# Two experts side by side on TensorE's columns, with whole-row down matrices and whole-row adds

## What was changed

Two experts (a pair) are computed at once: one on the lower, one on the upper 64 columns of TensorE, each over the whole width of its matrix. The order of loads and products becomes: gate of both experts of pair p, down of both of pair p-1, up of both of pair p; only the last pair's down matrices are used one after the other. Down matrices are loaded as one whole row per partition (16 KB in the first stage, 8 KB in the second) instead of two pieces of half that. The results of a pair are added as 128 whole rows in one indirect DMA instead of two of 128 half rows, except for the last pair. The hidden values (`gb`, `hb`, `hTb`) have one buffer instead of two, `yb` two whole-row buffers instead of four half-row ones. The extra blocks compute as before.

```diff
-            for e in range(NE + 1):
-                order += [("a", e)] * (e < NE) + [("d", e - 1)] * (e > 0) + [("b", e)] * (e < NE)
+            for p in range(NP + 1):
+                for kind, q in (("a", p), ("d", p - 1), ("b", p)):
+                    if 0 <= q < NP:
+                        order += [(kind, 2 * q), (kind, 2 * q + 1)]
...
+            done = 2 * (e // 2) + 2 if kind == "d" else e // 2 + 1
+            sp.wait_ge(S(name), since(name) + done)
...
+        def pair_up(bank, xT, views, ff, k0, k1):
+            for k in range(k0, k1):
+                for h in range(2):
+                    last = nc.tensor.matmul(ps[64 * h:64 * h + 64, bank, 0:ff], xT[:, k, 64 * h:64 * h + 64],
+                                            views[h][:, k * ff:k * ff + ff], start=k == 0, stop=k == KD - 1)
+            return last
...
+        def pair_down(n, downs, ff):
+            for c in range(ff // P):
+                for h in range(2):
+                    last = nc.tensor.matmul(ps[64 * h:64 * h + 64, 6 + n, :], hTb[:, c, 64 * h:64 * h + 64],
+                                            by_rows(downs[h])[:, c, n * 512:n * 512 + 512], start=c == 0,
+                                            stop=c == ff // P - 1)
+            return last
...
+                gates_ = landed_pair("a", p)
+                n("xready", p + 1)
+                if p:
+                    n("silu", p)
+                pair_up(0, xT, gates_, ff, 0, KD // 2)
+                if p:
+                    n("hready", p)
...
+                    turn_h(hb[:, 0:ff], ff // P).then_inc(S(f"hturned{m}"), 1)
+                pair_up(0, xT, gates_, ff, KD // 2, KD).then_inc(S(f"upa{m}"), 1)
...
+                if p + 1 < NP:
+                    turn(p + 1)
+                if q >= 0:
+                    downs = landed_pair("d", q)
+                    n("hTready", q + 1)
...
+                    for hf in range(2):
+                        pair_down(hf, downs, ff).then_inc(S(f"ysum{m}"), 1)
+                linears = landed_pair("b", p)
+                pair_up(1, xT, linears, ff, 0, KD).then_inc(S(f"up{m}"), 1)
...
+            for h in range(2):
+                unit_landed(pe, m, ff, ("d", NE - 2 + h))
+                n("hTready", NP)
+                n("yready", NE - 2)
+                last_down(h, unit_view(ff, UNIT_AT["d", NE - 2 + h]), ff).then_inc(S(f"ysum{m}"), 1)
...
-                add_rows(pool, m, rowdst[:, expert(e):expert(e) + 1], yb[:, e % 4, :]).then_inc(S(f"yadd{m}_{e % NG}"), 16)
...
+                pool.indirect_dma_start(out=acc(m), out_offset=bass.IndirectOffsetOnAxis(ap=rowtok[:, q:q + 1], axis=0),
+                                        in_=yb[:, q % 2, :], in_offset=None, bounds_check=SEQ - 1, oob_is_err=False,
+                                        compute_op=ALU.add).then_inc(S(name), 16)
...
             if kind == "d":
-                return wc[0, e].rearrange("(h i c) n -> i h (c n)", h=2, c=ff // 2 // P)
+                return wc[0, e].rearrange("(i c) n -> i (c n)", c=ff // P)
```

More of the change, by code:

```diff
@@ L33 @@
 OVER_MAX = NOV - 1
-NROWTOK = NE // 2 + NOV
+NP = NE // 2
+NROWTOK = NP + NOV
 FF1 = 512
@@ L86, in split_two_pi @@
     return c1, c2, TWO_PI - c1 - c2
+YADDED = (16 * (NP // 2), 16 * (NP // 2 + 1))
 def shared_semaphores():
@@ L142, in shared_semaphores @@
     shared["wr9_in"] = ("wr6_in", 16)
-    for g in range(NG):
-        shared[f"yadd9_{g}"] = (f"yadd6_{g}", 16 * EG)
+    for g in range(2):
+        shared[f"yadd9_{g}"] = (f"yadd6_{g}", YADDED[g])
     for what, family, first, n in (("lt", "sp_exp", 3, T), ("lsum", "k_done", 4, T), ("rowtok", "sp_ang", 1, 1),
@@ L148, in shared_semaphores @@
         shared[f"{what}9"] = (family, first + n)
-    for what, n in (("upa", NE), ("up", NE), ("silu", NE), ("hready", NE), ("hturned", NE), ("hTready", NE), ("ysum", NE),
-                    ("yready", NE), ("xturned", NE // 2), ("xready", NE // 2)):
+    for what, n in (("upa", NP), ("up", NP), ("silu", NP), ("hready", NP), ("hturned", NP), ("hTready", NP), ("ysum", NE),
+                    ("yready", NE), ("xturned", NP), ("xready", NP)):
         shared[f"{what}9"] = (f"{what}6", n)
@@ L1770, in late_dve @@
                 L(dve.tensor_copy(cnt[:, 0, :], ps[:, 5, 0:NE]))
-                L(dve.tensor_scalar(rowdst[:, 0:NE], ps[:, 6, 0:NE], 2.0, col("row_half"), ALU.mult, ALU.add))
+                L(dve.tensor_scalar(rowdst[:, 0:2], ps[:, 6, 0:NE].rearrange("p (v u) -> p v u", u=EG)[:, 2:4, EG - 1], 2.0,
+                                    col("row_half"), ALU.mult, ALU.add))
                 dve.wait_ge(S(f"gexp{m}"), since(f"gexp{m}") + 2)
@@ L1849, in build @@
         xTb = work[:, 4 * D:6 * D].rearrange("p (a k s) -> p a k s", a=2, k=KD)
[L1850 to L1853, removed]
+        yb = work[:, 6 * D:8 * D].rearrange("p (a n) -> p a n", a=2)
+        gb = work[:, 8 * D:8 * D + 512]
+        hb = work[:, 8 * D + 512:9 * D]
+        hTb = work[:, 9 * D:9 * D + 512].rearrange("p (c s) -> p c s", s=P)
         turned_x = ps[:, 2:4, :].rearrange("p a (b s) -> p (a b) s", s=P)
@@ L1915, in unit_eaten, with by_chunk, last_down @@
             name = {"a": f"upa{m}", "b": f"up{m}", "d": f"ysum{m}"}[kind]
-            sp.wait_ge(S(name), since(name) + e + 1)
+            done = 2 * (e // 2) + 2 if kind == "d" else e // 2 + 1
+            sp.wait_ge(S(name), since(name) + done)
         def by_rows(view):
             return view.rearrange("p (c n) -> p c n", n=D)
-        def by_chunk(v, ff):
-            return v.rearrange("p (i c) -> p c i", c=ff // 2 // P)
+        def by_chunk(v, n):
+            return v.rearrange("p (i c) -> p c i", c=n)
+        def pair_up(bank, xT, views, ff, k0, k1):
[11 more added lines that the diff above has]
+            return last
+        def last_down(h, down, ff):
+            for c in range(ff // P):
+                for hf in range(2):
+                    last = nc.tensor.matmul(ps[64 * hf:64 * hf + 64, 6 + h, :], hTb[:, c, 64 * h:64 * h + 64],
+                                            by_rows(down)[:, c, hf * 512:hf * 512 + 512], start=c == 0,
+                                            stop=c == ff // P - 1)
+            return last
         def turn_tile(src):
@@ L1941, in up_matmuls, with turn_h @@
             return last
-        def turn_h(bank, h, ff):
-            for c in range(ff // 2 // P):
-                last = nc.tensor.transpose(ps[:, bank, c * P:c * P + P], by_chunk(h, ff)[:, c, :], ident[:, :])
+        def turn_h(h, n):
+            for c in range(n):
+                last = nc.tensor.transpose(ps[:, 4, c * P:c * P + P], by_chunk(h, n)[:, c, :], ident[:, :])
             return last
@@ L1968, in turn, with landed_pair @@
                 turn_tile(xg[:, j % 4, :]).then_inc(S(f"xturned{m}"), 1)
+            def landed_pair(kind, p):
+                for e in (2 * p, 2 * p + 1):
+                    unit_landed(pe, m, ff, (kind, e))
+                return [unit_view(ff, UNIT_AT[kind, e]) for e in (2 * p, 2 * p + 1)]
             pe.sem_inc(S(f"over{m}_upsum"), 1)
@@ L1973, in moe_pe @@
             turn(0)
-            for i in range(NE + 1):
-                j = i - 1
-                if i == 8:
+            for p in range(NP):
+                q = p - 1
+                if p == 5:
                     late_pe(m)
-                if i == 12 and m == 6:
+                if p == 6 and m == 6:
                     for name in sorted(set(RECYCLED.values()) - {f"over6_{what}" for what in OVER_NAMES}):
                         pe.sem_clear(S(name))
[L1981 to L1995, removed]
-                    gates_pe(m)
[L1997 to L2002, removed]
-                        n("gslot", 1)
[L2004 to L2012, removed]
@@ new lines, in moe_pe @@
+                xT = xTb[:, p % 2, :, :]
+                gates_ = landed_pair("a", p)
[5 more added lines that the diff above has]
+                    n("hready", p)
+                    if p >= 2:
+                        n("hTready", p - 1)
+                    turn_h(hb[:, 0:ff], ff // P).then_inc(S(f"hturned{m}"), 1)
+                pair_up(0, xT, gates_, ff, KD // 2, KD).then_inc(S(f"upa{m}"), 1)
@@ new lines, in moe_pe @@
+                if p == 0:
+                    gates_pe(m)
+                if p + 1 < NP:
[3 more added lines that the diff above has]
+                    n("hTready", q + 1)
+                    if q == 0:
+                        n("gslot", 1)
+                    else:
+                        n("yready", 2 * q)
+                    for hf in range(2):
+                        pair_down(hf, downs, ff).then_inc(S(f"ysum{m}"), 1)
@@ new lines, in moe_pe @@
+                linears = landed_pair("b", p)
+                pair_up(1, xT, linears, ff, 0, KD).then_inc(S(f"up{m}"), 1)
+            n("hready", NP)
+            n("hTready", NP - 1)
+            turn_h(hb[:, 0:ff], ff // P).then_inc(S(f"hturned{m}"), 1)
+            for h in range(2):
```

(118 more changed lines are left out.)

5 lines of the change are left out of this document (removed).

## What the kernel has to compute

```python
def expert_block(args):
    xb, e = args
    return (jax.nn.silu(xb @ w1[e]) * (xb @ w3[e])) @ w2[e]

y_rows = lax.map(expert_block, (x_blocks, blk_e)).reshape(P, D)
y = jax.ops.segment_sum(y_rows * row_gate[:, None].astype(y_rows.dtype), row_tok, num_segments=T + 1)[:T]
```

## The kernel as it stood

| | us |
|---|---|
| median of 3 runs | 1780.92 |
| lowest and highest | 1778.34, 1784.96 |
| span of the profiled execution (its own time 1778.34) | 1778.3 |
| first expert stage, from the first gather to the last down product | 562 to 1038 |
| second expert stage, the same | 1515 to 1759 |

### Its profile

The page is one execution under the profiler, slowest core; times in us unless marked ns, Lnnn a source line. Parts: engine busy times, 40 slices in busy tenths (PEclk is TensorE's granted clock), DMA queues, the critical chain, the costliest instruction groups (busy, mean ns, idle before and its releaser), DMA issues.

```text
span 1778.3 us, 22884 instructions
## 1 busy us (share of the span) xinstructions
PE 1595.6 (90%) x9029; PEld 875.7 (49%) x9029; DVE 538.9 (30%) x1227; ACT 331.9 (19%) x710; POOL 391.3 (22%) x377
## 2 busy tenths in 40 slices
PE   7999999999998998877777759999999999899886
PEld 4445666444545554433343336444444445667553
DVE  3865554743324221010010022614400015321110
ACT  3002553212322000000000030413510003111111
POOL 0121442696201111111111110015201010233222
PEclk9999999999998999999999989999999999999999
DMA  8333111254557999999999977921042265999996
GB/s 311 104 119 131 48 48 60 74 205 156 196 233 262 404 413 418 414 420 418 417 421 418 412 223 225 268 95 48 1 81 61 95 252 205 346 397 398 400 402 234
DMA packets 103479, 437.16 MB, mean 246 GB/s; under 512 B 16248, under 2 KB 23960, under 8 KB 77136
## 3 DMA queue, kind: packets, MB, share of 16 engines
q1 hardware_dynamic: 75888, 387.12, 56.3%
q0 software_dynamic: 18320, 30.76, 6.4%
q10 hardware_dynamic: 9168, 17.84, 2.7%
HBM read 410.98 MB, written 40.65 MB: 254 GB/s over the span
## 4 chain that ended last, share of the span: by engine, by line
PE 62%; DMA 26%; DVE 4%; ACT 2%; issue 2%; POOL 2%; SPq 1%; ACTq 0%; POOLq 0%; DVEq 0%
PE ps L278 27%; DMA ring<-in_w 19%; PE ps L1938 9%; PE ps L1471 5%; DMA ring<-in_w_expert_up 4%; PE ps L1954 4%; PE ps L756 2%; PE ps L761 2%; PE ps L2463 2%; PE ps L1455 2%; DMA ring<-in_w_expert_down 1%; PE ps L811 1%; PE ps L844 1%; SPq L2135 1%; PE ps L2972 1%
## 5 line engine op out<-in xcount | busy, mean ns | idle before, releaser
L1938 PE MATMUL ps<-ring,work 128*64 128x256 f32 (+1 forms) x2784 | 254.0, 332 | 41.8 <-DMA ring<-in_w 29.2
L278 PE MATMUL ps<-kept,ring 128*128 128x512 f32 x592 | 256.1, 593 | 4.3 <-ACT kept L542 1.3
L1938 PEld LDWEIGHTS ps<-ring,work 128*64 128x64 f32 x2784 | 174.1, 138 | 126.9 <-DMA ring<-in_w 47.8
L278 PEld LDWEIGHTS ps<-kept,ring 128*128 128x128 f32 x592 | 111.8, 190 | 145.9 <-issue 142.0
L2066 DVE TENSOR_TENSOR work<-work,ps 128x256 f32<-128x256 f32 (+1 forms) x64 | 22.7, 354 | 500.7 <-PE ps L1938 500.7
L1954 PE MATMUL ps<-ring,work 128*64 128x512 f32 x536 | 127.4, 611 | 33.9 <-DMA ring<-in_w 25.0
L2107 POOL DMA_INDIRECT hres<-work,rowdst x33 | 51.7, 1567 | 404.9 <-ACT work L2032 390.3
L1938 PE MATMUL ps<-kept,work 128*64 128x256 f32 (+1 forms) x1280 | 115.9, 329 | 20.1 <-DMA kept<-in_w 14.3
L278 PE MATMUL ps<-ring,kept 128*128 128x512 f32 (+1 forms) x320 | 125.1, 550 | 0.6 <-PE ps L278 0.6
L1938 PEld LDWEIGHTS ps<-kept,work 128*64 128x64 f32 x1280 | 79.6, 137 | 59.8 <-DMA kept<-in_w 22.8
L2022 ACT ACTIVATE work<-ps 128x256 f32<-128x256 f32 (+1 forms) x64 | 21.1, 330 | 438.9 <-PE ps L1938 438.9
(11 more groups left out here) (476 smaller groups left out, 1970.8 us busy)
## 6 DMA issues: line engine op xcount, KB each, us to landing
ring<-in_w SPq DMA_DIRECT2D x65, 2048.0 KB, 42.1
kept<-in_w SPq DMA_DIRECT2D x28, 2048.0 KB, 42.6
ring<-in_w_in SPq DMA_DIRECT2D x13, 2048.0 KB, 14.4
ring<-in_w_expert_down SPq DMA_DIRECT2D x23, 1024.0 KB, 23.0
ring<-in_w_expert_gate SPq DMA_DIRECT2D x22, 1024.0 KB, 20.9
ring<-in_w_expert_up SPq DMA_DIRECT2D x22, 1024.0 KB, 23.2
kept<-in_w_expert_gate SPq DMA_DIRECT2D x10, 1024.0 KB, 23.3
kept<-in_w_expert_down SPq DMA_DIRECT2D x10, 1024.0 KB, 23.4
```

The lines of the kernel that those rows point to most:

```text
L278: last = nc.tensor.matmul(out_, l, r, start=i == 0, stop=i == len(pairs) - 1)
L1938: last = nc.tensor.matmul(dst[64 * hf:64 * hf + 64, :], xT[:, k, :], view[:, k * ff + hf * hw:k * ff + hf * hw + hw], start=k == 0, stop=k ...
```

## A guess before measuring

Both expert stages were taken as bound by their weight stream; 15 us less from transfers and 9 us more at the stage edges, net 6 us faster, gave 1774 us, 8 times in 10 between 1758 and 1790.

## On the chip

About level: a run takes 0.2% more time than it did.

| | before | after |
|---|---|---|
| median, us (8 runs each, taken together) | 1779.91 | 1783.78 |
| lowest and highest, us | 1778.34, 1784.96 | 1783.27, 1786.33 |
| span of the profiled execution, us | 1778.3 | 1781.4 |

The ratio is 1.002 (95% interval 1.001 to 1.0029): the change costs 1.8 to 5.2 us. One correction to the table ahead: the 1778.34 us put beside the span of before is the lowest time and not that of the profiled execution. In every run with both numbers a profiled execution's time lies 1.8 to 1.9 us above its span, which puts that of before at about 1780 us, the median.

What follows compares the result with a forecast made beforehand.

Steps and rivals of the forecast that it cites:

- the gain of the transfers: Both expert stages: fewer packets for the same bytes, from whole-row down matrices and whole-row adds, together 15 us less.
- Down matrices in whole rows: Weight queue: 4096 packets fewer out of each stage at 15 ns over 16 engines, 4 us less each.
- The 15 ns: Weight packets, 420 ns at 11.1 KB and 219 ns at 5.6 KB: a line leaves about 15 ns that size doesn't explain.
- Adds in whole rows: Indirect queue: 4096 rows become 2048 of double length; at most 10 us per stage, 3.5 us taken.
- The cost at the edges: Start and end of both expert stages: stream gaps and later products behind the last load, together 9 us more.
- The gap at the start of the first stage: A pair's matrices are freed together, so the stream runs dry there for some 3 us.
- The tail of the first stage: Behind the last load: up product 7.0 instead of 3.5 us, two down products after one turn; about 3 us later.
- The rival on the other side: Nine places freed in pairs starve the stream repeatedly; an idle microsecond per pair gives about 1797 us; slower by over 0.5%: 0.18.
- That TensorE's own work got cheaper: Both expert stages: side-by-side experts halve the number of matmuls and leave the columns; that lies off the path.

Runs made afterwards that it cites:

- the pairing alone: Kernel after with both transfer changes undone (two-piece down matrices, half-row adds), pairing and order kept: 1790.08 us, 1.0052 times the kernel before.
- the two with another order at the end: Kernel after with the last pair's up matrices ahead of the former pair's down matrices: 1782.54 us; with the first pair's up product first as well: 1781.16 us.

## Afterwards

### Why the prediction was right or wrong

The forecast was 6 us faster: 15 us gained by cheaper transfers, 9 us lost at the edges of the two expert stages. (From the 1780.92 us known then that is 1775 us, not the 1774 stated.) The kernel became 3.9 us slower by the medians (ratio 1.002, 1.001 to 1.0029). The direction was wrong. That the time still fell into the range of 1758 to 1790 us, and within 0.5% of before, which had the highest chance, is owed to the width of the two and not to the sum.

**The main cause.** Computing experts in pairs, with a pair's matrices waited for and freed together, costs more than larger transfers bring. With the pairing kept and both transfer changes undone the kernel took 1790.1 us, 1.0052 times the kernel before (1.0039 to 1.0066), which is 9.3 us; the transfers give back 5.7 of them (with an uncertainty of about 3). Pairing, the new order and the fewer buffers for hidden values and results came together in all runs and were not measured one by one.

**The step that failed** is the gain of the transfers: 15 us forecast, about 6 measured. Larger packets do speed up the stream, as forecast, but both terms were sized too high.

- Down matrices in whole rows, forecast 4 us a stage from 4096 fewer packets at 15 ns each. With only the down matrices back in two pieces the kernel was slower by 2.5 us in all (uncertain by 3). The weight stream shows some 11 ns a packet and 1.8 us in each of the two stretches watched, 380 and 180 us long. The 15 ns came from a line through two stages with different packet sizes, read in windows (640 to 1030 and 1500 to 1740 us) that reach beyond the stretches in which the stream is full. In 640 to 1020 and 1560 to 1740 us of the kernel before, a packet takes 423.6 ns at 11.2 KB (94.6% of 380 us for 13577 packets) and 217.3 ns at 5.6 KB (88.4% of 180 us for 11718), and the same line gives 11 ns. Packets of two sizes in the same stretch of that trace say so too: 312 ns for 8 KB and 613 for 16 KB in the first, 161 for 4 KB and 312 for 8 KB in the second, so two small ones take 10 to 11 ns more than one large one. The down matrices loaded ahead of the stage gain nothing in the full stream, which would take more off the forecast; that is argued, not tested.
- Adds in whole rows, forecast 3.5 us a stage. With only the adds back in half rows the kernel was slower by 1.2 us in all (uncertain by 2); the weight stream shows 1.2 us in 380 and 1.4 us in 180. Back in half rows, 1800 more indirect packets raise that queue's share from 5.9% to 6.4% of 380 us, 17 ns for each, where a third of the mean indirect packet, 25 to 28 ns, had been taken. The mean hid two kinds: of the 1800 packets 808 are of 8 bytes and take 9 ns each, while a half row of 2 KB takes 176 ns.

The Trainium skill, DMA: Bandwidth & Descriptors, section "Why small descriptors are slow (HBM only)", names as fixed costs about 3 cycles on an internal bus for a packet and 32 bytes of metadata for a DMA operation. With the 850 MHz and about 27 GiB/s per engine of the same page that is an estimate of some 4.6 ns. The stream and the packets of two sizes show 10 to 11 ns here, more than this estimate; the 2.5 us by the times would be 5 ns for each of 8192 packets, but their uncertainty spans both.

**The cost at the edges** was forecast at 9 us and measured at 9.3, but the closeness is in part luck, as it isn't all where it was put. For the pairing alone the traces show 10.2 us: 5.2 in the first stage (6 forecast), 3.0 in the second (3 forecast), and 2.0 between the two, which weren't forecast.

- The gap at the start of the first stage was read rightly: from 580 to 588 us the stream lacks 2.8 us of full engines, where it had been full, and the first pair's up product moved ahead made the gap 1.3 us.
- The tail of the first stage, with the pairing alone, is longer by 3.0 us counted from where the engines' shares add up to the stream's end. Only 1.2 of these lie behind the landing of the last down matrix (5.4 us instead of 4.1); the rest is that the sixteen engines end less evenly, for which no run gives the reason.
- The 2.0 us between the stages lie on code that the change doesn't touch: 128 matmuls of the second block took 29.7 us after (29.8 with the pairing alone) instead of 27.8, beginning at a granted clock of 0.50 instead of 1.00. The five traces of paired kernels with the original order at the end all show that stretch between the stages at 478.5 to 479.0 us; before, and in the two with another order at the end, it is 476.6 us. The medians of those two lie 2 us above their profiled executions, so the low figure may be the rarer one there. That the change causes it is likely by this, and not shown.

**The cure of the edges was overrated.** Moving the last pair's up matrices ahead was expected to bring 7.5 us and brought 1.6 (uncertain by 2 to 3). Behind the last load of a whole pair there stood 16 us of TensorE work either way (from 1022.9 to 1039.5 us, and from 1023.6 to 1039.3). With the first pair's up product moved ahead as well it was 3.2 us in all (uncertain by 2 to 3), which makes the kernel level with before (1.0002, 0.9993 to 1.0011). Some 3 of the 9 us can thus be had back by order alone; the rest wasn't isolated further.

**The rival on the other side**, that pairwise freeing starves the stream again and again, did not happen: from 640 to 1020 us the weight queue held 95.0% of the engines (94.6% before), though nine places now turn in pairs, and with the pairing alone it delivered 152.87 MB there against 152.36 before.

That TensorE's own work got cheaper brought nothing that shows, as forecast: its matmul instructions fell from 9029 to 6981 and its busy time from 1595.6 to 1587.9 us, and the kernel with the pairing alone was slower all the same.

### What to carry to other kernels

When a stage is bound by a stream that already runs at its engines' full share, larger packets buy only the fixed part of a packet; find that part from packets of two sizes in one full stretch of the trace, or by changing the packets alone, and not by a line through two stages whose windows reach beyond the full stretch. Then ask what stands behind the stream's last load: grouping two units doubles the product behind it and the wait ahead of it. That cost is paid once a stage and was larger than the gain here. Reordering loads can shorten a tail only if less work then stands behind the last load that a large product needs.

### What the runs showed of the hardware

- Going from 8 KB to 16 KB pieces (4 to 8 KB in the second stage) for a third of the weights raised the stream by 0.5% (153.20 to 153.92 MB in 380 us) and 1.0% (66.18 to 66.86 MB in 180 us).
- In the full stream of the kernel before, a weight packet took 161 ns at 4 KB, 312 ns at 8 KB and 613 ns at 16 KB.
- Dropping 15 indirect adds a stage and doubling the length of the remaining rows lowered the indirect queue's share from 6.4% to 5.9% of 380 us, 1.9 us of sixteen engines, and the weight stream got 1.2 us of it.
- The same 128 matmuls began at half clock or at full clock, 1.9 us apart, in kernels whose first stage ended 1.1 us apart. At 1052 to 1056 us the granted clock was 0.95 before and 0.54 after, and at 1064 to 1068 us, where the 128 matmuls begin, 1.00 and 0.50; TensorE had taken up work again at 1049.3 and 1050.3 us. Why so small a shift decides it, no run shows. The Trainium skill, TensorE: Matmul & The Clock Gate, section "Part 1: The HAM clock gate (the 'warmup' mystery)", describes two levels of 1.2 and 2.4 GHz, with activity releasing the higher one; the 0.50 and 1.00 of these windows agree with the two levels.
